# Fetching half of an expert's up weights, and all of its down weights, in transfers of 4 MB

## The chip, the cores and the metric

The kernel runs on one core of a Trainium2 chip. The metric is device time in microseconds, the median of several executions. The profile is that of one execution: the engines PE (TensorE; PEld is its weight load), DVE (VectorE), ACT (ScalarE), POOL (GpSimd) and SP (SyncE), and the core's 16 DMA engines. An instruction that issues a DMA appears under the name of its engine with a q (SPq, POOLq).

## The reference

A decoder block on 512 tokens of width 1024, float32. A convolution branch and a windowed attention branch are merged; then comes a mixture of experts, which this change is about, and a final RMSNorm:

```python
def moe_ffn(u, w_router, b_router, w_mlp1, b_mlp1, w_mlp2, b_mlp2):
    t = u.reshape(-1, D)
    logits = (t @ w_router + b_router).astype(F32)      # 32 experts
    top_val, top_idx = lax.top_k(logits, TOP_K)         # 4 of them per token
    gate = jax.nn.softmax(top_val, axis=-1)
    ...
    def expert_block(args):
        xb, e = args
        h = xb @ w_mlp1[e] + b_mlp1[e]                  # 1024 -> 2048, "up"
        glu, lin = jnp.split(h, 2, axis=-1)
        glu = jnp.minimum(glu, SWIGLU_LIMIT)
        lin = jnp.clip(lin, -SWIGLU_LIMIT, SWIGLU_LIMIT)
        a = glu * jax.nn.sigmoid(SWIGLU_ALPHA * glu) * (lin + 1)
        return a @ w_mlp2[e] + b_mlp2[e]                # 1024 -> 1024, "down"
    ...
    out = jnp.zeros((T, D), u.dtype).at[row_tok].add(ys * row_gate[:, None].astype(ys.dtype))
```

Each expert has 8 MB of up weights and 4 MB of down weights, 32 experts have 403 MB, and every one of them is read.

## The kernel before

Up to about 500 us of the span the kernel computes the two branches and the routing. Then every engine runs a loop over *pieces*. A piece is an expert with up to 96 of its tokens, in three groups of 32 (`NG`, `G`); here there are 32 pieces. A piece with more than 64 tokens works on three groups and is called *wide* in this document; one with fewer works on two and is called *narrow*. The list of pieces is made on the chip; as the trace shows it, the order is wide, narrow, narrow, then 13 times wide, narrow, then three narrow ones.

**Weights.** The up weights lie in one buffer `t.w1` of 64 KB per partition, as eight slices of 128 rows (`k` from 0 to 7); the down weights in one buffer `t.w2` of 32 KB per partition (`b` from 0 to 3). There is no second buffer: a slice is loaded for the next piece as soon as the present piece has used it. SP issues six transfers of 2 MB per piece, in this order: `w1` slices 0-1, 2-3, 4-5, 6-7 (L1006), `w2` halves 0-1 and 2-3 (L1009). Each has its own semaphore, and ahead of each SP waits until PE has used that part (`s_w1used`, four per piece; `s_w2used`, two per piece). In HBM each part is laid out so that a partition's 16 KB of it are contiguous.

**PE's work on a piece** (`work`, L1173 on; `up` L1136, `down` L1162): slices 0 to 3 for all groups, slice by slice, with the one-hot product that finds the tokens of a later piece between (L1111); the bias spread (L1120); slices 4 to 7 group by group, so that slices 4-5 and 6-7 come free only in the last group; turns of the activations (L1148, `turn_act`) and of the next piece's tokens (L1129, `turn`); then `down` for each group. PE waits for slices 0-1, 2-3, 4-5, 6-7 and for either half of the down weights separately, in the first group that needs each.

**The other engines.** DVE adds the bias and forms the SwiGLU of a group (`gated`, L1293 to L1302) with ACT's sigmoid (L1082), and copies the turned activations out (L1306); `down` of a group waits for that copy. ACT scales the result of `down` by the gate into `ysb` (L1094). POOL fetches the tokens of the piece after the next with an indirect DMA (the *gather*, L1029) and, when ACT has written the last group, writes `ysb` to `y_rows` in HBM with another (the *scatter*, L1053). In the next piece DVE waits until the scatter of the piece before has landed, and only then copies the new row numbers over the old ones (`sidx`, L1393); its next instruction is `gated` of group 0:

```python
            dve.wait_ge(t.s_scat, i * 16)
            dve.tensor_copy(t.sidx[:, :], t.srow[:, bass.ds(i, 1)]).then_inc(t.s_sidx, 1)
            for g in range(NG):
                gated(i, g, step, base)
```

SP's transfers go through DMA queue q1, POOL's gathers and scatters through q0; both run on the same 16 DMA engines.

Of the kernel before, what the change touches and what calls it, by code (L numbers as in the profile page):

```python
# [30 lines left out]
P = 128  # L31
D = 1024
SEQ = 512
TT = SEQ // P
KB = D // P
# [11 lines left out]
E = 32  # L47
# [3 lines left out]
NG = CAP // G  # L51
K_EACH = 4
PAIRS = KB // 2
FC = 256
LIMIT = 7.0
ALPHA = 1.702
# [115 lines left out]
def keep_running(pe, t, count):  # L172

    for _ in range(count):
        pe.matmul(t.bank[4][:, 0:FC], t.kf[:, K_ONE:K_ONE + P], t.b2[:, 0:FC], start=True, stop=True)

# [14 lines left out]
def program(nc, t, moe):  # L191
# [5 lines left out]
    with nc.Block() as block:  # L197

        @block.sync
        def _(sp):  # L200
            for q in range(4):
                sp.dma_start(t.xT[:, 2 * q:2 * q + 2, :], t.d_xT[:, 2 * q:2 * q + 2, :]).then_inc(t.s_xT[q], 16)

            for s in range(NSLOT):
                sp.dma_start(t.wring[:, s, :], t.d_dense[s]).then_inc(t.s_w[s], 16)
                if s == 1:
                    sp.dma_start(t.kf[:, :], t.d_kf).then_inc(t.s_kf, 16)
            with sp.Fori(1, C_KV // NSLOT) as r:
                for s in range(NSLOT):
                    sp.wait_ge(t.s_prod, (r - 1) * NSLOT + s + 1)  # L210
                    sp.dma_start(t.wring[:, s, :], t.d_dense[bass.ds(r * NSLOT + s, 1)].rearrange("a p n -> (a p) n")).then_inc(t.s_w[s], 16)
            for n in range(C_KV, C_GATE + NSLOT):
                if n not in SKIP:
                    if n - NSLOT not in SKIP:
                        sp.wait_ge(t.s_prod, used(n - NSLOT))
                    sp.dma_start(t.wring[:, n % NSLOT, :], t.d_dense[n]).then_inc(t.s_w[n % NSLOT], 16)
            with sp.Fori(C_GATE // NSLOT + 1, N_CHUNK // NSLOT) as r:
                for s in range(NSLOT):
                    sp.wait_ge(t.s_prod, (r - 1) * NSLOT + s - 1)
                    sp.dma_start(t.wring[:, s, :], t.d_dense[bass.ds(r * NSLOT + s, 1)].rearrange("a p n -> (a p) n")).then_inc(t.s_w[s], 16)  # L220

            sp.wait_ge(t.s_prod, used(C_WOUT - 1))
            sp.dma_start(t.h[:, :, :], t.d_x.rearrange("(a p) d -> p a d", p=P)).then_inc(t.s_x, 16)

            sp.wait_ge(t.s_merge, 2 * KB)
            for q in range(PAIRS - 1):
                sp.dma_start(t.w1[:, 2 * q:2 * q + 2, :], t.d_w1[0, q]).then_inc(t.s_w1[q], 16)
            for q in range(2):
                sp.dma_start(t.w2[:, 2 * q:2 * q + 2, :, :], t.d_w2[0, q]).then_inc(t.s_w2[q], 16)

            for j in range(TT):
                sp.wait_ge(t.s_u2, j + 1)
                sp.dma_start(t.d_u2[j * P:(j + 1) * P, :], t.u2[:, j, :]).then_inc(t.s_u2out, 16)
            moe["sync"](sp)
# [743 lines left out]
def mixture(nc, t):  # L978
# [14 lines left out]

    def moe_sync(sp):
        sp.wait_ge(t.s_u2out, 16 * TT)
        sp.dma_start(t.w1[:, KB - 2:KB, :], t.d_w1[0, PAIRS - 1]).then_inc(t.s_w1[PAIRS - 1], 16)
        sp.wait_ge(t.s_lists, 1)
        n = piece_count(sp)
        last = sp.value_load(t.lists[0:1, P + 1:P + 2], min_val=E - 1, max_val=E + MORE - 1)

        sp.dma_start(t.gfin[:, :], t.d_gfin.partition_broadcast(P)).then_inc(t.s_fin, 16)
        with sp.Fori(1, n) as i:
            e = expert_of(sp, i)
            for q in range(PAIRS):
                sp.wait_ge(t.s_w1used, i * PAIRS + (q + 1 - PAIRS))
                sp.dma_start(t.w1[:, 2 * q:2 * q + 2, :], t.d_w1[bass.ds(e, 1), q].rearrange("e p a n -> (e p) a n")).then_inc(t.s_w1[q], 16)  # L1006
            for q in range(2):
                sp.wait_ge(t.s_w2used, i * 2 + (q - 1))
                sp.dma_start(t.w2[:, 2 * q:2 * q + 2, :, :],  # L1009
                             t.d_w2[bass.ds(e, 1), q].rearrange("e p j a n -> (e p) j a n")).then_inc(t.s_w2[q], 16)  # L1010

        sp.wait_ge(t.s_scat, last * 16)
        for r in range(TOPK - 1):
            if r:
                sp.wait_ge(t.s_w1used, last * PAIRS + r)
            sp.dma_start(t.early[r], t.d_y4[:, :, r, :]).then_inc(t.s_early[r], 16)

        sp.wait_ge(t.s_sum, TT)
        sp.wait_ge(t.s_scat, n * 16)
        for j in range(TT):  # L1020
            sp.dma_start(t.u2[:, j, :], t.d_y4[:, j, TOPK - 1, :]).then_inc(t.s_hin[j], 16)
        for j in range(TT):
            sp.wait_ge(t.s_res, j + 1)
            sp.dma_start(t.out[j * P:(j + 1) * P, :], t.u2[:, j, :]).then_inc(t.s_out, 16)
        sp.wait_ge(t.s_out, 16 * TT)
# [33 lines left out]
    def moe_scalar(act):  # L1059
# [14 lines left out]
        with act.Fori(0, n) as i:  # L1074
# [3 lines left out]
            for half in range(2):  # L1078
                act.activation(t.b1[:, half * FC:(half + 1) * FC], bank[PY[half]][:, FC:], ACT.Copy).then_inc(t.s_b1, 1)  # L1079
            for g in range(NG):  # L1080
# [24 lines left out]
    def moe_tensor(pe):  # L1105
# [45 lines left out]
        def down(i, g, last):  # L1151

            pe.wait_ge(t.s_ae, i * NG + g + 2)
            pe.wait_ge(t.s_ysb, i * NG + (2 if g == 2 else 1))
            if g == 0:
                pe.wait_ge(t.s_b1, i * 2 + 2)
            for b in range(4):
                if g == 0 and b % 2 == 0:
                    pe.wait_ge(t.s_w2[b // 2], i * 16 + 16)
                for x in range(2):  # L1160
                    for c in range(4):
                        mm = pe.matmul(bank[PY[g % 2]][c * G:(c + 1) * G, 0:FC], t.aT[:, g, x, b * G:(b + 1) * G], t.w2[:, b, x, c * FC:(c + 1) * FC],  # L1162
                                       start=(b == 0 and x == 0), stop=(b == 3 and x == 1), tile_position=(0, c * G))
                if g == last and b % 2:
                    mm.then_inc(t.s_w2used, 1)
                if b == 2 and g < last:
                    turn_act(i, g + 1)
                    if g + 2 == NG - 1 and last < NG - 1:
                        after(t.s_at)
            if g < last:  # L1170
                mm.then_inc(t.s_y, 1)

        def work(i, groups):  # L1173

            last = groups - 1
            for k in range(K_EACH):
                if k % 2 == 0:
                    pe.wait_ge(t.s_w1[k // 2], i * 16 + 16)
                for g in range(groups):
                    mm = up(k, g)  # L1180
                if k % 2:
                    mm.then_inc(t.s_w1used, 1)
                if k == 1:
                    pe.wait_ge(t.s_slots, i + 3)
                    dispatch(i + 2)
            pe.wait_ge(t.s_ysb, i * NG + 1)
            spread_bias(i)
            for g in range(groups):
                if g == NG - 1:
                    pe.wait_ge(t.s_slots, i + 4)  # L1190
                    turn_act(i, 0)
                for k in range(K_EACH, KB):
                    if g == 0 and k % 2 == 0:
                        pe.wait_ge(t.s_w1[k // 2], i * 16 + 16)
                    mm = up(k, g)
                    if g == last and k % 2:
                        mm.then_inc(t.s_w1used, 1)
                if g < last:
                    mm.then_inc(t.s_up, 1)
            if groups < NG:  # L1200
                pe.wait_ge(t.s_slots, i + 4)
                after(t.s_up)
                turn_act(i, 0)
            turn(i + 1)
            down(i, 0, last)
            down(i, 1, last)
            if groups == NG:
                down(i, 2, last)
            else:
                after(t.s_y)  # L1210
# [21 lines left out]
        n = piece_count(pe)  # L1232
# [11 lines left out]
    def moe_vector(dve):  # L1244
# [40 lines left out]
        def gated(i, g, chain, base):  # L1285
# [3 lines left out]
            else:  # L1289
                dve.wait_ge(t.s_w1used, i * PAIRS + PAIRS)  # L1290
            if g == 0:
# [139 lines left out]
def build(nc, io):  # L1431
    with ExitStack() as ctx:
        t = Tensors()
# [30 lines left out]
        def sems(name, n):  # L1464
            return [sem(f"{name}_{i}") for i in range(n)]
# [207 lines left out]
        t.s_xT = sems("s_xT", 4)  # L1673
        t.s_w = sems("s_w", NSLOT)
        t.s_w1 = sems("s_w1", PAIRS)
        t.s_w2 = sems("s_w2", 2)
        t.s_early = sems("s_early", TOPK - 1)
        t.s_hin = sems("s_hin", TT)

# [37 lines left out]
def lay_out(a):  # L1717
# [6 lines left out]
    def by_channel(v):  # L1724
# [18 lines left out]
        "d_wr": a["w_router"][0].reshape(KB, P, E).transpose(1, 0, 2).reshape(P, KB * E),  # L1743
        "d_br": a["b_router"][0], "d_gfin": a["g_final"],
        "d_b2": np.tile(a["b_mlp2"][0], (TT, 1)), "d_b1": b1,
        "d_w1": a["w_mlp1"][0].reshape(E, PAIRS, 2, P, 2 * D).transpose(0, 1, 3, 2, 4),
        "d_w2": a["w_mlp2"][0].reshape(E, 2, 2, 2, P, D).transpose(0, 1, 4, 2, 3, 5),
    }


# [11 lines left out]
```

## Time and profile before

| | |
|---|---|
| median of three runs | 1530.13 us (1528.08 to 1532.41) |
| span of the profiled execution | 1526.3 us |
| mean granted TensorE clock | 0.980 |
| PE busy | 1392.7 us, 91% |
| DVE, ACT, POOL busy | 47%, 39%, 22% |
| moved by the DMA engines | 473.95 MB, mean 311 GB/s |
| the 192 transfers of weights, 2 MB each | median 21.0 us from issue to landing |

The profile gives the span of its execution, from the first to the last instruction, 3.8 us below the median of the runs. Busy shares are means over the whole program: in the first third PE, DVE and ACT share the work and the DMA engines are mostly idle; in the loop over the pieces PE and the DMA engines are both nearly always busy.

### The profile page before, as it was taken

How to read it: one execution, taken by the hardware profiler on the slowest of the kernel's cores; microseconds unless marked ns; L12 is line 12 of the kernel's file. 1: busy time of each engine (PE TensorE's matmuls, PEld its weight loads, DVE VectorE, ACT ScalarE, POOL GpSimd, SP SyncE). 2: the span in 40 equal slices, each digit the busy share in tenths (PEclk: the TensorE clock that was granted, in tenths of full speed). 3: DMA queues.
4: the chain of work that ended last, by engine and by line, in shares of the span. 5: the costliest groups of instructions: out<-in, count | busy, mean ns of one | idle time of the engine just before them, and what ended most of it. 6: DMA issues, size and time to landing. Idle time of an engine off the chain costs nothing.

```text
span 1526.3 us, 34263 instructions
## 1 busy us (share of the span) xinstructions
PE 1392.7 (91%) x12957; PEld 743.5 (49%) x12958; DVE 712.6 (47%) x1761; ACT 597.6 (39%) x1198; POOL 332.3 (22%) x222
## 2 busy tenths in 40 slices
PE   6999899899999889999999999999999999999882
PEld 4888776566777343344334333343333433434331
DVE  7999978887225532233233322332233322333237
ACT  4544445754226133334233333333333433334323
POOL 2778786411651000000000000000000000000000
PEclk9999999999999999999999999999999999999996
DMA  4322221111339699999999999999999999999996
GB/s 173 97 96 82 97 83 65 47 43 42 103 108 383 228 389 429 424 429 426 427 429 429 425 424 419 429 417 418 426 411 429 416 416 426 410 428 411 427 408 251
DMA packets 51522, 473.95 MB, mean 311 GB/s; under 512 B 9249, under 2 KB 9633, under 8 KB 26913
## 3 DMA queue, kind: packets, MB, share of 16 engines
q1 hardware_dynamic: 41856, 455.19, 72.5%
q0 software_dynamic: 8480, 16.79, 2.9%
q10 hardware_dynamic: 1152, 1.54, 0.3%
q8 instruction: 20, 0.33, 0.1%
q14 instruction: 14, 0.11, 0.0%
HBM read 470.34 MB, written 16.78 MB: 319 GB/s over the span
## 4 chain that ended last, share of the span: by engine, by line
PE 55%; DMA 25%; DVE 9%; issue 5%; POOL 3%; ACT 3%; DVEq 1%; SPq 0%; POOLq 0%; ACTq 0%
PE bank L1136 24%; DMA big<-in_d_w 23%; PE bank L1162 12%; PE bank L533 12%; DMA y_rows<-mix,sidx 2%; POOL ring_r L247 2%; DVE bank L803 1%; PE bank L1148 1%; PE bank L1129 1%; PE bank L642 1%; PE bank L655 1%; DVE negm L849 1%; PE bank L1120 1%; POOL big L259 1%; DVE sm L846 1%
## 5 line engine op out<-in xcount | busy, mean ns | idle before, releaser
L1136 PE MATMUL bank<-big,ring 128*32 128x512 f32 x4992 | 567.2, 600 | 47.8 <-DMA big<-in_d_w 28.9
L1136 PEld LDWEIGHTS bank<-big,ring 128*32 128x32 f32 x4992 | 151.7, 110 | 379.3 <-issue 331.6
L1162 PE MATMUL bank<-big,mix 128*32 128x256 f32 x4992 | 290.5, 382 | 12.1 <-DMA big<-in_d_w 12.0
L1162 PEld LDWEIGHTS bank<-big,mix 128*32 128x32 f32 x4992 | 163.7, 110 | 109.7 <-DMA big<-in_d_w 18.7
L1094 ACT ACTIVATE mix<-bank,sgate 32x256 f32<-32x256 f32 x384 | 178.4, 465 | 66.5 <-PE bank L1162 42.8
L1082 ACT ACTIVATE ring<-ring 128x256 f32<-128x256 f32 x96 | 40.0, 416 | 312.3 <-DVE ring L1295 312.3
L1029 POOL DMA_INDIRECT ring<-u_rows,gidx x34 | 34.4, 1011 | 559.3 <-PE bank L1129 545.7
L1079 ACT ACT_TABLE_LOAD x32 | 41.1, 1283 | 235.4 <-PE bank L1120 235.4
L533 PE MATMUL bank<-mix_r,sm_r 128*128 128x512 f32 x304 | 121.6, 400 | 7.5 <-POOL ring_r L247 7.5
L533 PE MATMUL bank<-mix_r,ring_r 128*128 128x512 f32 x320 | 124.6, 389 | 0.0
L533 PE MATMUL bank<-uT_r,sm_r 128*128 128x512 f32 x304 | 118.4, 390 | 0.0
L803 DVE SCALAR_TENSOR_TENSOR bank<-big,chan,bank 128x512 f32<-128x512 f32 x176 | 116.6, 749 | 0.0
L1053 POOL DMA_INDIRECT y_rows<-mix,sidx x32 | 30.0, 937 | 388.0 <-ACT mix L1094 388.0
L247 POOL TENSOR_TENSOR ring_r<-ring,sm_r 128x1024 fp32r<-128x1024 f32 x40 | 98.3, 2459 | 57.3 <-ACT sm_r L323 56.7
L1263 DVE COPY rowf<-bank 96x7 f32<-96x7 f32 x34 | 5.5, 160 | 200.4 <-PE bank L1111 200.4
L1306 DVE COPY mix<-bank 128x256 f32<-128x256 f32 x96 | 40.7, 424 | 122.1 <-PE bank L1148 122.1
L1293 DVE TENSOR_TENSOR ring<-bank,b 128x512 f32<-128x512 f32 x96 | 65.7, 685 | 44.1 <-PE bank L1136 43.3
L1277 DVE CAST lT_r<-kf 128x128 fp32r (+1 forms) x33 | 7.5, 227 | 158.3 <-PE bank L1120 145.5
L533 PEld LDWEIGHTS bank<-mix_r,sm_r 128*128 128x128 f32 x304 | 57.2, 188 | 22.3 <-issue 5.6
L533 PEld LDWEIGHTS bank<-mix_r,ring_r 128*128 128x128 f32 x320 | 60.1, 188 | 13.8 <-issue 1.7
L533 PEld LDWEIGHTS bank<-uT_r,sm_r 128*128 128x128 f32 x304 | 57.1, 188 | 12.1
L274 POOL TENSOR_TENSOR odd<-odd,angles 128x512 f32<-128x512 f32 x40 | 51.8, 1294 | 15.4 <-ACT angles L365 13.1
(304 smaller groups left out, 1723.9 us busy)
## 6 DMA issues: line engine op xcount, KB each, us to landing
big<-in_d_w SPq DMA_DIRECT2D x192, 2048.0 KB, 21.0
ring<-in_d_dense SPq DMA_DIRECT2D x66, 512.0 KB, 3.3
big<-y_rows SPq DMA_DIRECT2D x2, 2048.0 KB, 21.5
xT<-in_d_xT SPq DMA_DIRECT2D x4, 512.0 KB, 5.9
uT<-in_d_x SPq DMA_DIRECT2D x1, 2048.0 KB, 8.4
u_rows<-xT SPq DMA_DIRECT2D x4, 512.0 KB, 3.6
xT<-y_rows SPq DMA_DIRECT2D x1, 2048.0 KB, 14.8
xT<-y_rows SPq DMA_DIRECT2D x4, 512.0 KB, 5.4
```

Of the source, the lines that this page charges most:

```text
L247: pool.tensor_tensor(t.wlo[:, slot, :], t.wring[:, slot, :], hi.bitcast(F32), ALU.subtract).then_inc(t.s_wlo, 1)
L274: pool.tensor_tensor(t.odd[:, :], t.odd[:, :], t.xcos[:, x % 2, :], ALU.add).then_inc(t.s_third, 1)
L533: mm = pe.matmul(out, a, b, start=start and i == 0, stop=stop and i == 2)
L803: conv.add(dve.scalar_tensor_tensor(row if k == TAPS_V - 1 else acc, tap(k), weight(k), acc, ALU.mult, ALU.add))
L1029: pool.indirect_dma_start(out=t.xg[:, :], out_offset=None, in_=t.d_u2, in_offset=bass.IndirectOffsetOnAxis(ap=t.gidx[:, 0:1], axis=0), bou ...
L1079: act.activation(t.b1[:, half * FC:(half + 1) * FC], bank[PY[half]][:, FC:], ACT.Copy).then_inc(t.s_b1, 1)
L1082: act.activation(t.sig[:, g, :], t.hb[:, g, 0:FC], ACT.Sigmoid, scale=ALPHA).then_inc(t.s_sig, 1)
L1094: out = act.activation(t.ysb[slot, c * FC:(c + 1) * FC], bank[PY[g % 2]][c * G:(c + 1) * G, 0:FC], ACT.Copy, scale=t.sgate[slot, bass.ds(i ...
L1136: mm = pe.matmul(halves(bank[g][c * G:(c + 1) * G, :], FC), t.xe[:, k, PLACE[g]:PLACE[g] + G], cols, start=(k == 0), stop=(k == KB - 1), t ...
L1162: mm = pe.matmul(bank[PY[g % 2]][c * G:(c + 1) * G, 0:FC], t.aT[:, g, x, b * G:(b + 1) * G], t.w2[:, b, x, c * FC:(c + 1) * FC], start=(b ...
L1293: dve.tensor_tensor(t.hb[:, g, :], bank[g][:, :], t.b1[:, :], ALU.add).then_inc(t.s_hfree, 1)
L1306: dve.tensor_copy(t.aT[:, g, :, :], halves(bank[PT[g]][:, 0:2 * P], P)).then_inc(t.s_ae, 1)
```

## The change

The weights of slices 4 to 7 of the up matrix come in one transfer of 4 MB, and so do all down weights; slices 0-1 and 2-3 keep their 2 MB each. So a piece has four transfers, not six. The layout in HBM follows: each half of the up weights, and the down weights, have 32 KB contiguous per partition (a transfer of slices 0-1 takes 16 KB out of such a run). SP issues the second half of the up weights when PE has used slices 6-7 of the piece before, and the down weights when PE has used both halves. PE waits for the whole second half ahead of slice 4 and for all down weights ahead of `b` 0. The first piece's last 2 MB still come apart, with a semaphore of their own, which later pieces find already raised (`ALONE`).

```diff
             for q in range(PAIRS - 1):
-                sp.dma_start(t.w1[:, 2 * q:2 * q + 2, :], t.d_w1[0, q]).then_inc(t.s_w1[q], 16)
-            for q in range(2):
-                sp.dma_start(t.w2[:, 2 * q:2 * q + 2, :, :], t.d_w2[0, q]).then_inc(t.s_w2[q], 16)
+                sp.dma_start(t.w1[:, 2 * q:2 * q + 2, :], t.d_w1[0, q // 2, :, 2 * (q % 2):2 * (q % 2) + 2, :]).then_inc(t.s_w1[q], 16)
+            sp.dma_start(t.w2[:, :, :, :], t.d_w2[0]).then_inc(t.s_w2, 16)
...
-        sp.dma_start(t.w1[:, KB - 2:KB, :], t.d_w1[0, PAIRS - 1]).then_inc(t.s_w1[PAIRS - 1], 16)
+        sp.dma_start(t.w1[:, KB - 2:KB, :], t.d_w1[0, 1, :, 2:4, :]).then_inc(t.s_w1[PAIRS - 1], 16)
...
-            for q in range(PAIRS):
+            for q in range(2):
                 sp.wait_ge(t.s_w1used, i * PAIRS + (q + 1 - PAIRS))
-                sp.dma_start(t.w1[:, 2 * q:2 * q + 2, :], t.d_w1[bass.ds(e, 1), q].rearrange("e p a n -> (e p) a n")).then_inc(t.s_w1[q], 16)
-            for q in range(2):
-                sp.wait_ge(t.s_w2used, i * 2 + (q - 1))
-                sp.dma_start(t.w2[:, 2 * q:2 * q + 2, :, :],
-                             t.d_w2[bass.ds(e, 1), q].rearrange("e p j a n -> (e p) j a n")).then_inc(t.s_w2[q], 16)
+                sp.dma_start(t.w1[:, 2 * q:2 * q + 2, :],
+                             t.d_w1[bass.ds(e, 1), 0, :, 2 * q:2 * q + 2, :].rearrange("e p a n -> (e p) a n")).then_inc(t.s_w1[q], 16)
+            sp.wait_ge(t.s_w1used, i * PAIRS)
+            sp.dma_start(t.w1[:, 4:8, :], t.d_w1[bass.ds(e, 1), 1].rearrange("e p a n -> (e p) a n")).then_inc(t.s_w1[2], 16)
+            sp.wait_ge(t.s_w2used, i * 2)
+            sp.dma_start(t.w2[:, :, :, :], t.d_w2[bass.ds(e, 1)].rearrange("e p j a n -> (e p) j a n")).then_inc(t.s_w2, 16)
...
-                if g == 0 and b % 2 == 0:
-                    pe.wait_ge(t.s_w2[b // 2], i * 16 + 16)
+                if g == 0 and b == 0:
+                    pe.wait_ge(t.s_w2, i * 16 + 16)
...
-                        pe.wait_ge(t.s_w1[k // 2], i * 16 + 16)
+                        pe.wait_ge(t.s_w1[k // 2], 16 if k // 2 in ALONE else i * 16 + 16)
...
-        "d_w1": a["w_mlp1"][0].reshape(E, PAIRS, 2, P, 2 * D).transpose(0, 1, 3, 2, 4),
-        "d_w2": a["w_mlp2"][0].reshape(E, 2, 2, 2, P, D).transpose(0, 1, 4, 2, 3, 5),
+        "d_w1": a["w_mlp1"][0].reshape(E, 2, 4, P, 2 * D).transpose(0, 1, 3, 2, 4),
+        "d_w2": a["w_mlp2"][0].reshape(E, 4, 2, P, D).transpose(0, 3, 1, 2, 4),
```

## Rows read from the trace of the kernel before

**Rows 1.** Stretches (us): busy time and records of each engine, granted clock, DMA share, GB/s.

```profile
549.60:1492.00 942.40, 887.26 (x10244) 368.57 (x10236) 299.92 (x949) 332.40 (x699) 58.82 (x61) 0.99 1.00 422
570.00:580.00 10.00, 9.62 (x118) 3.83 (x107) 2.62 (x13) 5.26 (x12) 0.93 (x1) 1.00 1.02 434
590.00:600.00 10.00, 10.00 (x142) 6.29 (x143) 6.47 (x18) 3.52 (x10) 1.01 (x1) 0.83 1.00 427
```

**Rows 2.** SP's issues in order of time: start, us to the last one's end, line, count.

```profile
598.74 2.06 SPq L1009 DMA_DIRECT2D big<-in_d_w  x2
...
633.83 2.06 SPq L1009 DMA_DIRECT2D big<-in_d_w  x2
...
753.58 2.06 SPq L1009 DMA_DIRECT2D big<-in_d_w  x2
...
1190.86 2.06 SPq L1009 DMA_DIRECT2D big<-in_d_w  x2
...
1253.41 2.06 SPq L1009 DMA_DIRECT2D big<-in_d_w  x2
...
1404.22 2.06 SPq L1009 DMA_DIRECT2D big<-in_d_w  x2
...
1435.14 2.06 SPq L1009 DMA_DIRECT2D big<-in_d_w  x2
```

**Rows 3.** PE in order of time, a narrow and a wide piece: start, us, line, count, [idle before].

```profile
1192.94 3.64 PE L1136 MATMUL bank<-big,ring 128*32 128x512 f32 x32 [0.56 <-issue]
...
1208.05 0.44 PE L1148 MATMUL bank<-kf,mix 128*128 128x128 f32 x2
...
1212.18 1.07 PE L1162 MATMUL bank<-big,mix 128*32 128x256 f32 x16 [1.17 <-DMA big<-in_d_w]
...
1229.86 1.92 PE L1136 MATMUL bank<-big,ring 128*32 128x512 f32 x16
1233.32 5.36 PE L1136 MATMUL bank<-big,ring 128*32 128x512 f32 x48 [1.53 <-DMA big<-in_d_w]
1238.60 0.44 PE L1148 MATMUL bank<-kf,mix 128*128 128x128 f32 x2
...
1243.35 2.80 PE L1162 MATMUL bank<-big,mix 128*32 128x256 f32 x48
```

**Rows 4.** DMA in a stretch of 62 us of the loop: packets, queues (packets, MB, share), issues to landing.

```profile
DMA packets 2230, 26.14 MB, mean 422 GB/s; under 512 B 445, under 2 KB 445, under 8 KB 698
...
q1 hardware_dynamic: 1723, 25.10, 95.9%
q0 software_dynamic: 507, 1.04, 4.3%
...
y_rows<-mix,sidx POOLq DMA_INDIRECT x2, 9.6
```

**Rows 5.** Issue to landing: the last scatter; down weights issued at 1253, 633 and 541 us.

```profile
DMA to landing us min/median/max: 5.1/5.1/5.1
...
DMA to landing us min/median/max: 16.5/18.1/19.7
...
DMA to landing us min/median/max: 10.5/12.4/14.2
...
DMA to landing us min/median/max: 8.6/10.6/12.6
```

**Rows 6.** DVE in order of time, narrow piece, then wide piece.

```profile
1205.13 0.15 DVE L1393 CAST sidx<-srow 96x1 int32 x1 [2.78 <-DMA y_rows<-mix,sidx]
...
1207.15 0.43 DVE L1302 TENSOR_TENSOR mix<-mix,ring 128x256 f32<-128x256 f32 x1
...
1232.78 0.15 DVE L1393 CAST sidx<-srow 96x1 int32 x1 [1.66 <-DMA y_rows<-mix,sidx]
```

**Rows 7.** PE, and a stretch, in the narrow piece that follows a narrow one.

```profile
589.87 0.44 PE L1148 MATMUL bank<-kf,mix 128*128 128x128 f32 x2 [1.86 <-DVE mix L1302]
...
590.90 4.48 PE L1162 MATMUL bank<-big,mix 128*32 128x256 f32 x48
```

**Rows 8.** DMA of the first phase (60 to 200 us), where every weight packet holds 4 KB.

```profile
q1 hardware_dynamic: 3456, 12.58, 26.9%
```

More of the change, by code:

```diff
@@ L53 @@
 PAIRS = KB // 2
+ALONE = (3,)
 FC = 256
@@ L1193, in work @@
                     if g == 0 and k % 2 == 0:
-                        pe.wait_ge(t.s_w1[k // 2], i * 16 + 16)
+                        pe.wait_ge(t.s_w1[k // 2], 16 if k // 2 in ALONE else i * 16 + 16)
                     mm = up(k, g)
@@ L1675, in build @@
         t.s_w1 = sems("s_w1", PAIRS)
-        t.s_w2 = sems("s_w2", 2)
+        t.s_w2 = sem("s_w2")
         t.s_early = sems("s_early", TOPK - 1)
```

## The prediction, made before the changed kernel was run

> **What bounds the kernel now.** I read the stretches first. From 549.6 us, when the first down weights of the loop land, to 1492.0 us, when the last do, the 16 DMA engines are busy all the time and move 422 GB/s, while PE is busy for 887 of 942 us [rows 1]. Two engines are near their limit, so I looked for the one that sets the pace, and when. SP's issues tell it. From the down weights of one wide piece to those of the next but one, two pairs of a wide and a narrow piece, pass 753.58 - 633.83 = 119.75 us, 59.9 us a pair; later a pair takes 1253.41 - 1190.86 = 62.55 us, and over all 13 pairs the mean is (1404.22 - 598.74) / 13 = 61.96 us [rows 2]. PE's order of time says why. In the later pair PE waits twice for weights, 1.17 us ahead of the second down half in the narrow piece and 1.53 us ahead of slices 6-7 in the wide one [rows 3]. Without them the pair is 62.55 - 2.70 = 59.85 us, which is the early period. So a pair is 59.9 us of PE's chain or 62.55 us of transfers, whichever is longer. The kernel starts with weights ahead, uses that up, and then goes at the pace of the transfers. PE's chain has only 2.7 us to spare per pair.
>
> Then I read what else PE's chain needs. In the narrow piece DVE waits 2.78 us for the scatter of the piece before; 2.45 us after that wait ends, the last SwiGLU operation is done (1207.15 + 0.43 - 1205.13), and PE's turn follows at 1208.05, 0.47 us later [rows 3, 6]. So a scatter that lands later by more than about 0.4 us is late for PE. In the wide piece the wait ends at 1232.78, its group could be done 2.45 us later, at 1235.23, and PE's turn, at 1238.60, would be at 1237.07 without the 1.53 us of waiting: 1.8 us to spare [rows 3, 6]. One place shows such a lateness already: in the narrow piece that follows a narrow one, PE waits 1.86 us for DVE, and the 48 records behind it take 4.48 us at a lower granted clock, a third of that stretch at the lower of the two levels (1.2 instead of 2.4 GHz), where 48 take 2.80 us elsewhere [rows 1, 3, 7]. Such a stall costs 1.7 us more than its length.
>
> **The change, part by part.** *Two issues less per piece on SP*: SP waits for PE between its issues, so 0. *Same bytes*, in the same order: 0. *Later issue*: the second half of the up weights is issued when slices 6-7 are used, not 4-5, 16 records or 1.92 us later in the last group [rows 3]; the down weights when the second half is used, 2.06 us less one issue, some 1.7 us later [rows 2]. Behind them on SP only slices 0-1 of the next piece wait, issued 6 us after the down weights, so nothing is pushed. The later issue is hidden by the queue: with nothing ahead of it a transfer of the down weights lands after 8.6 us, in the pairs after 16.5, at the tightest place after 10.5 [rows 5]. So 8 us are spare, 2 at the tightest. Only the first one, issued at 541 us to an idle queue, moves the stream, by at most 1.7 us. *Later use*: PE needs 4 MB, not 2, ahead of slice 4 and of `down`, so where it waits for transfers it has 16 records of up or 32 of down (1.9 us each) still to do that it had done before. In the pairs this moves PE against the stream and does not lengthen the period; at the last piece it lengthens the end, by 1.9 us.
>
> *Longer packets*. This is the term that decides. In a stretch of 62 us, 2230 - 698 = 1532 packets are of 8 KB or more; with 25.10 MB they are the 16 KB runs of a partition, unsplit, and they take 0.959 x 16 x 62 / 1532 = 0.62 us each on their engine [rows 4]. The runs become 32 KB, so on 2/3 of the weights I expect packets of 1.24 us. Who waits behind them? The scatters. With weights beside it a scatter lands after 9.6 us, the last one, with none, after 5.1 [rows 4, 5]: 4.5 us, 7.3 packets of 0.62 us. In the same stretch q0 has 507 packets in four transfers, 507 / 4 / 16 = 7.9 per engine and transfer [rows 4]. So each small packet waits for about one weight packet. The Trainium skill says this of the chip ("DMA: Bandwidth & Descriptors", Queues, rings and completion order): an engine goes round between the rings that have work, and drains a whole packet before it switches. The rows agree for 16 KB; it speaks against longer packets.
>
> No packet of 32 KB is in this trace. Bounds for the delay e of a scatter: 0, if the hardware cuts the run into 16 KB or bounds what goes ahead by bytes; 4.5 us, if every small packet meets a packet twice as long. I take 2/3 of 4.5, 3.0 us, since 2/3 of the weights come so, less the share of time in which the queue is then dry (4%): 2.85 us. Narrow piece: 2.85 - 0.4 = 2.45 us of stall, longer than the 1.86 us behind which the clock fell, so 1.7 us more. Wide: 2.85 - 1.8 = 1.05 us. The pair: 59.9 + 2.45 + 1.7 + 1.05 = 65.1 us, which passes the transfers' 62.55. Against the mean of 61.96 that is 3.1 us, times 13 pairs 41 us. Piece 2, stalled already and at the low clock, takes 2.85 more. The three narrow pieces at the end go by the transfers, 30.9 us each (1435.14 - 1404.22) [rows 2]; PE's chain with the stall, about 24.3 + 1.86 + 2.85 = 29, stays under it. That leaves the 1.9 us of the last piece. Sum: 41 + 2.9 + 1.9 = 46 us. Against the span of 1526.3 us that is 1572; the runs' median stands 3.8 us above the span, so 1530.1 + 46 = 1576. With e = 4.5: 59.9 + 4.1 + 1.7 + 2.7 = 68.4, 84 us in the pairs, some 1620; with e = 2.4 and no lower clock the pair is 59.9 + 2.0 + 0.6 = 62.5 and costs nothing in the pairs, and this is the point from which it decides (1.4 with the lower clock). PE's gather of tokens is delayed as well, but is wanted a piece later.
>
> **The rivals.** *No change.* The 32 KB run goes as two packets, or a scatter is held up by less than 1.4 us. Then the stream sets the pace as before: 0 to 1.7 us at the head, 0 to 1.9 at the end: 1530 to 1534. For it: no row shows a packet over 16 KB. Against it: the 16 KB run is two slices of 8 KB merged to one.
>
> *Faster.* A longer packet carries less fixed time. In the first phase 3072 packets of 4 KB (12.58 MB) take 0.269 x 16 x 140 / 3072 = 0.196 us [rows 8]; with 0.62 us for 16 KB a straight line has 0.054 us of fixed time, and 32 KB would take 1.19 instead of 1.24 us: 4.4% on 2/3 of the weights, 2.9% of 942 us, 27 us as the far end. Against it: undisturbed stretches reach 434 GB/s now [rows 1], 0.60 us a packet, so part of the line is latency of the first phase; and it pays only if PE's chain, 59.9 us, isn't lengthened. I price it at 10 us: 1520. The Trainium skill's rule points here too ("SBUF — State Buffer", The DMA setup-cost knee: coalesce into the largest transfer, because of about 2 us fixed per transfer); by its figure 62 transfers fewer would save an estimated 124 us. The trace disagrees: in a filled queue the two down halves, issued 1.73 us apart, land 16.5 and 19.7 us after issue, so 4.9 us apart, which is 2.1 MB at 427 GB/s with no fixed time between them [rows 2, 5].
>
> *Slower by the waits alone.* If the queue ran dry at each merged transfer, every pair would pay the 1.7 to 1.9 us four times, about 7 us, 62.55 + 7 in place of 62.55: 90 us, 1620. It decides only where less than 2 us are spare at the issue; 8 are [rows 5].
>
> **How the numbers follow.** Scatters delayed enough to stall PE: 0.57. Slower by the waits: 0.06. No change: 0.22. Faster: 0.15. A run can tell 0.3%, 4.6 us, from no change. So faster 0.15, same 0.22, slower 0.63. The likeliest gives 1576 us; its own range, e from 1.8 to 4.5, is 1545 to 1620. For 8 in 10 the range must take in no change and part of the faster cases: 1524 to 1612.
>
> **What would show it.** Right: weight packets of 32 KB (some 1024 packets of weights in a 62 us stretch, not 1532); a scatter that lands after 12 to 14 us; PE waiting for DVE ahead of the turn (L1148) in every narrow piece, a few us; pairs of about 65 us; a DMA share under 1 in the loop; at the head down weights issued at 543, not 541 us. Wrong: scatters at 9.6 us, or late scatters with a pair still at 62.5 (PE's margins misread), or pairs under 62 us with over 425 GB/s.

## The result, and the profile after

| | before | changed |
|---|---|---|
| median | 1531.27 us (1528.08 to 1533.95, 4 runs) | 1571.38 us (1562.66 to 1573.21, 4 runs) |
| ratio, 95% interval | | 1.025, 1.022 to 1.028: slower |
| span of the profiled execution | 1526.3 us | 1569.1 us |
| mean granted TensorE clock | 0.980 | 0.965 |

The forecast was 1576 us, 46 more; the medians differ by 40.1, the spans by 42.8. The line numbers of the changed kernel's loop are 2 higher than before (L1148 is L1150, L1393 is L1395). First the loop as one stretch, and one pair of pieces, with the columns of [rows 1]:

```profile
549.00:1530.00 981.00, 905.19 (x10260) 378.00 (x10264) 300.30 (x950) 333.13 (x700) 59.21 (x61) 0.97 0.97 406
1223.50:1288.20 64.70, 60.48 (x688) 24.97 (x688) 19.64 (x62) 21.65 (x47) 3.87 (x4) 0.97 0.96 405
```

The DMA engines are no longer busy all the time: 0.97, where [rows 1] has 1.00, and 406 GB/s, not 422. The stream has stopped being the bound. SP's issues of the down weights give the pace, as in [rows 2]:

```profile
542.78 0.33 SPq L1012 DMA_DIRECT2D big<-in_d_w  x1
...
604.71 0.33 SPq L1012 DMA_DIRECT2D big<-in_d_w  x1
...
1223.20 0.33 SPq L1012 DMA_DIRECT2D big<-in_d_w  x1
...
1288.14 0.33 SPq L1012 DMA_DIRECT2D big<-in_d_w  x1
...
1443.89 0.33 SPq L1012 DMA_DIRECT2D big<-in_d_w  x1
```

The 13 pairs take (1443.89 - 604.71) / 13 = 64.55 us each, where they took 61.96. That is 33.7 of the 42.8 us. What PE waits for in a pair shows in its order of time (answers to [rows 3]):

```profile
1240.21 0.44 PE L1150 MATMUL bank<-kf,mix 128*128 128x128 f32 x2 [1.45 <-DVE mix L1304]
...
1269.94 0.41 PE L1150 MATMUL bank<-kf,mix 128*128 128x128 f32 x2 [2.22 <-DVE mix L1304]
1270.28 5.34 PE L1138 MATMUL bank<-big,ring 128*32 128x512 f32 x32
...
1276.36 2.80 PE L1164 MATMUL bank<-big,mix 128*32 128x256 f32 x48
```

No wait for weights is left. PE waits for DVE instead, 1.45 us in the narrow piece and 2.22 us in the wide one, and behind the second wait 32 records of `up` take 5.34 us, where 32 take 3.64 in other places: the lower clock again (the granted clock from 1267.7 to 1275.6 us is 0.78). The waits of the whole program, longest first (who, for whom: us, times, longest), say what DVE was waiting for:

```profile
DVE sidx L1395 <- DMA y_rows<-mix,sidx: 160.9, 30, 7.8
...
PE bank L1150 <- DVE mix L1304: 64.0, 30, 5.1
...
DVE rowf L1270 <- DMA ring<-u_rows,gidx: 37.5, 17, 3.9
```

Before, DVE's wait for the scatter was 79.6 us over the same 30 times, and PE's for DVE 2.2 us in all. The chain that ended last says the same by line. Its largest items had been PE's `up` with 24% and the transfers of weights with 23%, and the scatter had 2%; now the scatter has 24%. First before, then after:

```profile
PE bank L1136 24%; DMA big<-in_d_w 23%; PE bank L1162 12%; PE bank L533 12%; DMA y_rows<-mix,sidx 2%; POOL ring_r L247 2%; DVE bank L803 1%; PE bank L1148 1%; PE bank L1129 1%; PE bank L642 1%; PE bank L655 1%; DVE negm L849 1%; PE bank L1120 1%; POOL big L259 1%; DVE sm L846 1%
```

```profile
DMA y_rows<-mix,sidx 24%; PE bank L1164 18%; PE bank L534 11%; PE bank L1138 6%; ACT mix L1096 5%; PE bank L1150 2%; PE bank L1131 2%; POOL ring_r L248 2%; DVE ring L1295 1%; DVE bank L804 1%; DVE mix L1300 1%; DVE mix L1304 1%; PE bank L643 1%; PE bank L656 1%; DVE negm L850 1%
```

Then the packets, in the 65 us of a pair, and the scatters' time from issue to landing over the whole program (answers to [rows 4, 5]):

```profile
DMA packets 1654, 26.21 MB, mean 403 GB/s; under 512 B 375, under 2 KB 375, under 8 KB 630
...
q1 hardware_dynamic: 1151, 25.17, 92.0%
q0 software_dynamic: 503, 1.05, 4.1%
...
DMA to landing us min/median/max: 10.3/12.2/13.5
```

There are 1654 - 630 = 1024 packets of weights, not 1532: half of 16 KB, half of 32 KB. They take 0.92 x 16 x 65 = 957 us of engine time; with 0.62 us for each of the 512 short ones, a long one takes (957 - 317) / 512 = 1.25 us. So 32 KB go as one packet, twice as long. The scatter lands after 12.2 us, not 9.6.

### The profile page after: what moved, and what is told of

Same layout as the page of the kernel before. It is cut to its first block, busy times and chain, and to the rows that moved or that the text cites. A ratio compares the mean times of both kernels' runs of the same rounds, so it can differ in the third digit from the quotient of the medians.

```text
span 1569.1 us, 34045 instructions
## 1 busy us (share of the span) xinstructions
PE 1408.0 (90%) x12957; PEld 751.9 (48%) x12958; DVE 711.9 (45%) x1761; ACT 598.0 (38%) x1198; POOL 339.3 (22%) x222
## 4 chain that ended last, share of the span: by engine, by line
PE 44%; DMA 25%; DVE 12%; issue 8%; ACT 7%; POOL 3%; DVEq 1%; POOLq 0%; ACTq 0%
DMA y_rows<-mix,sidx 24%; PE bank L1164 18%; PE bank L534 11%; PE bank L1138 6%; ACT mix L1096 5%; PE bank L1150 2%; PE bank L1131 2%; POOL ring_r L248 2%; DVE ring L1295 1%; DVE bank L804 1%; DVE mix L1300 1%; DVE mix L1304 1%; PE bank L643 1%; PE bank L656 1%; DVE negm L850 1%
## 5 line engine op out<-in xcount | busy, mean ns | idle before, releaser
L1138 PE MATMUL bank<-big,ring 128*32 128x512 f32 x4992 | 576.5, 610 | 20.6 <-issue 20.6
L1138 PEld LDWEIGHTS bank<-big,ring 128*32 128x32 f32 x4992 | 155.5, 112 | 357.8 <-issue 352.9
L1096 ACT ACTIVATE mix<-bank,sgate 32x256 f32<-32x256 f32 x384 | 178.7, 465 | 66.4 <-PE bank L1164 42.7
L1055 POOL DMA_INDIRECT y_rows<-mix,sidx x32 | 36.7, 1145 | 377.2 <-ACT mix L1096 377.2
L1150 PE MATMUL bank<-kf,mix 128*128 128x128 f32 x156 | 34.9, 306 | 64.0 <-DVE mix L1304 64.0
L1395 DVE CAST sidx<-srow 96x1 int32 x32 | 4.8, 150 | 160.9 <-DMA y_rows<-mix,sidx 160.9
```

The lines of the kernel that those rows point to most:

```text
L1055: pool.indirect_dma_start(out=t.d_y, out_offset=bass.IndirectOffsetOnAxis(ap=t.sidx[:, 0:1], axis=0), in_=t.ysb[:, :], in_offset=None, bou ...
L1096: out = act.activation(t.ysb[slot, c * FC:(c + 1) * FC], bank[PY[g % 2]][c * G:(c + 1) * G, 0:FC], ACT.Copy, scale=t.sgate[slot, bass.ds(i ...
L1138: mm = pe.matmul(halves(bank[g][c * G:(c + 1) * G, :], FC), t.xe[:, k, PLACE[g]:PLACE[g] + G], cols, start=(k == 0), stop=(k == KB - 1), t ...
L1150: mm = pe.transpose(bank[PT[g]][:, x * P:(x + 1) * P], t.a[:, g, x * P:(x + 1) * P], ident)
```

## The experiments

Every kernel was timed on the same chip as the kernel before, whose median there was 1532.05 us in the first four and 1531.31 us in the others. The theory, *packets*: a scatter waits behind longer packets, DVE behind the scatter, PE behind DVE. The rival, *waits*: 4 MB are issued later and waited for whole.

**Merged transfers in packets of 16 KB** (`merged_16k`): the changed kernel, but with two runs of 16 KB per partition in the layout of before.

```diff
-            sp.dma_start(t.w2[:, :, :, :], t.d_w2[bass.ds(e, 1)].rearrange("e p j a n -> (e p) j a n")).then_inc(t.s_w2, 16)
+            sp.dma_start(t.w2[:, :, :, :].rearrange("p (q j) a n -> p q (j a n)", q=2), t.d_w2[bass.ds(e, 1)].rearrange("e q p j a n -> p (e q) (j a n)")).then_inc(t.s_w2, 16)
```

> The changed kernel with its four transfers per piece, its issues and its waits, but each 4 MB transfer reads two runs of 16 KB per partition from the layout of before, so that no packet is longer than 16 KB. Packets (a scatter waits behind longer packets and PE behind the scatter): the scatter lands after 9.5 to 9.8 us again, a pair of pieces takes 62.5 us late in the loop, and the time is 1530 to 1535 us. Waits (4 MB are issued later and waited for whole): the time stays at 1571 us. Layout in HBM alone can't be told apart from packets by this run.

1540.89 us (1533.75 to 1542.01), ratio 1.0059 [1.0042, 1.0076]. The trace is that of the shortest run, 1533.75 us. Packets in 63 us of the loop, scatters to landing, and the waits:

```profile
DMA packets 2200, 26.58 MB, mean 422 GB/s; under 512 B 388, under 2 KB 388, under 8 KB 641
...
DMA to landing us min/median/max: 5.8/9.9/10.7
...
PE bank L1164 <- DMA big<-in_d_w: 16.9, 15, 1.7
...
PE bank L1150 <- DVE mix L1304: 2.8, 3, 2.0
```

There are 2200 - 641 = 1559 packets of weights, as many as short ones give. With the same issues and waits and short packets, scatters land early, PE waits for weights again and hardly for DVE, and 30 of the 40 us are gone. The 9 that stay are more than was expected; a run below takes them up. The layout in HBM went back together with the packets; `after_sidx_late`, below, keeps both the layout and the long packets, and loses nothing.

**Only the down weights merged, only the up weights merged** (`down_only`, `up_only`): the kernel before with one half of the diff each.

> The kernel before, with only the down weights in one transfer of 4 MB. In the trace of the changed kernel both scatters land when the transfer of down weights that runs beside them ends, so packets: nearly the whole loss, scatters after 11.5 to 13.3 us, 1555 to 1571 us. Waits: about half of the loss, 1550 us, with PE waiting for down weights.

> The kernel before, with only the second half of the up weights in one transfer of 4 MB. Packets: the scatter of the wide piece meets a part of these, the other few of them: scatters after 9.6 to 11 us, 1530 to 1545 us. Waits: about half of the loss, 1550 us.

Down weights alone: 1572.44 us, 1.0264 [1.0247, 1.0282], the whole loss. Up weights alone: 1535.96 us, 1.0021 [1.0007, 1.0034], 3.9 us. Of the 8.9 us by which the span of its trace (1535.2 us) exceeds that of the kernel before, 2.6 are there at the end of the 13 pairs and 5.1 arise behind the loop, which the last runs below take up. Scatters of the first, then of the second:

```profile
DMA to landing us min/median/max: 10.3/12.0/13.5
```

```profile
DMA to landing us min/median/max: 9.5/10.1/11.3
```

The two halves are equal in bytes, in packet length and in the kind of wait, and differ in when they move. PE frees the down weights just before a piece ends, they are issued as the next begins, and the scatter of the piece that ended is issued 2.8 to 4.8 us later: it runs beside them for most of its time. In the changed kernel's pair the down weights issued at 1223.2 and 1249.1 us land at 1236.1 and 1267.3, the second behind up weights that land at 1256.5, and the scatters issued at 1226.0 and 1253.9 land at 1237.6 and 1267.2 (down weights, then scatters):

```profile
DMA to landing us min/median/max: 12.9/12.9/12.9
...
DMA to landing us min/median/max: 18.2/18.2/18.2
```

```profile
DMA to landing us min/median/max: 11.6/11.6/11.6
...
DMA to landing us min/median/max: 13.3/13.3/13.3
```

So *waits*, which foresaw a half for each, fails, and not every long packet costs anything. Nor does every late scatter: in a pair of `up_only` the wide piece's scatter is issued at 1225.5 us, beside the 4 MB of up weights, and lands after 11.3 us. PE doesn't wait for DVE there, since it waits for those same weights, which land at 1235.3:

```profile
1235.35 8.77 PE L1141 MATMUL bank<-big,ring 128*32 128x512 f32 x64 [3.06 <-DMA big<-in_d_w]
```

**The wait moved** (`after_sidx_late`): the changed kernel, packets of 32 KB, but DVE waits for the scatter behind group 1.

```diff
-            dve.wait_ge(t.s_scat, i * 16)
-            dve.tensor_copy(t.sidx[:, :], t.srow[:, bass.ds(i, 1)]).then_inc(t.s_sidx, 1)
             for g in range(NG):
...
                 turned(i, g)
+                if g == 1:
+                    dve.wait_ge(t.s_scat, i * 16)
+                    dve.tensor_copy(t.sidx[:, :], t.srow[:, bass.ds(i, 1)]).then_inc(t.s_sidx, 1)
```

> The changed kernel, in which DVE waits for the scatter of the piece before, and copies the row numbers, only behind group 1, not ahead of group 0. The packets stay at 32 KB. Packets: scatters still land after 11 to 13.5 us, PE no longer waits for DVE ahead of its turns, the pair falls back to the pace of the transfers, 62 to 62.6 us, and the time is 1531 to 1540 us. If the longer packets cost PE by another way than this wait, the time stays above 1550 us. Waits: 1571 us.

1532.59 us (1529.04 to 1533.12), 1.0 [0.999, 1.0009]. Scatters to landing, and waits:

```profile
DMA to landing us min/median/max: 5.8/13.7/14.3
...
PE bank L1164 <- DMA big<-in_d_w: 21.1, 16, 1.9
DVE rowf L1270 <- DMA ring<-u_rows,gidx: 17.4, 11, 3.8
```

The scatters land later still, now that the stream is full again (the DMA share from 605 to 1400 us is 1.00), and nobody waits for them; PE waits for weights. The whole loss goes through this one wait, so neither the long packets nor their layout slow the stream itself. DVE still waits for late gathers and that costs nothing measurable.

**The same move in the kernel before** (`before_sidx_late`), to see whether it gains by itself.

> The kernel before, in which DVE waits for the scatter behind group 1, not ahead of group 0. Packets: only the second narrow piece's stall of 1.86 us and its 1.7 us at the lower clock go, PE starts its pairs earlier, but the stream of transfers sets the pace: 1528 to 1532 us, no change.

1531.54 us, 1.0001 [0.999, 1.0012]: no change, the stream is the bound there. So moving the wait makes long packets harmless and gives nothing more; no version here beats the kernel before.

**Shorter packets** (`before_8k`): the kernel before with two runs of 8 KB per partition in each transfer.

```diff
-        "d_w1": a["w_mlp1"][0].reshape(E, PAIRS, 2, P, 2 * D).transpose(0, 1, 3, 2, 4),
+        "d_w1": a["w_mlp1"][0].reshape(E, PAIRS, 2, P, 2 * D),
```

> The kernel before with its six transfers, each read as two runs of 8 KB per partition (laid out by slice in HBM). Packets: the scatter lands 7.3 packets of about 0.31 us after its 5.1 us, so after 7.4 us, not 9.6, and DVE waits about 2 us less for it per piece. The pairs go by the transfers, so the time stays at 1528 to 1534 us, if a packet has no fixed time. If it has the 0.054 us of the line through packets of 4 KB and 16 KB, the stream is 8 to 9% longer: 1600 us. Waits: nothing changes, scatters at 9.6 us.

1545.45 us, 1.0097 [1.008, 1.0114]. Scatters to landing; then SP's issues of down weights in two of the last narrow pieces, which go by the stream:

```profile
DMA to landing us min/median/max: 5.1/7.7/8.8
```

```profile
1451.51 2.10 SPq L1009 DMA_DIRECT2D big<-in_d_w  x2
...
1482.92 2.10 SPq L1009 DMA_DIRECT2D big<-in_d_w  x2
```

The scatter lands after 7.7 us, where 7.4 was expected. The time rises, though, between the two expectations: a piece takes 31.41 us of stream, not 30.92 [rows 2], for 768 packets more, 48 per engine. That is an estimated 0.49 / 48 = 10 ns of fixed time per packet, not 54; the layout in HBM changed with the packets, so part of it may be the layout's.

**The end held** (`after_end_held`, `merged_16k_end_held`): in the changed kernel the last scatter's issue on POOL takes 7.83 us while DVE adds fetched rows (POOL, then DVE in order of time):

```profile
1540.66 7.83 POOL L1055 DMA_INDIRECT y_rows<-mix,sidx  x1 [12.46 <-ACT mix L1096]
```

```profile
1538.53 9.16 DVE L1410 TENSOR_TENSOR uT<-uT,big 128x1024 f32<-128x1024 f32 x8
```

The other scatters' issues take 0.93 us. In both kernels DVE now holds those eight additions until POOL has issued.

```diff
             dve.wait_ge(t.s_early[r], 16)
+            if r == 1:
+                dve.wait_ge(t.s_go, n * 2 + 1)
...
+        pool.sem_inc(t.s_go, 1)
         pool.wait_ge(t.s_gather, n * 16 + 32)
```

> The changed kernel, in which DVE holds its last eight additions of fetched rows until POOL has issued the last scatter. If that issue took 7.83 us, not 1.2, because DVE's additions ran beside it, it takes about 1 us again, the rows land some 5 us earlier and the time is 1565 to 1568 us, the loop as in the changed kernel. If DVE has nothing to do with it, 1571 us or some us more.

> The kernel with merged transfers in packets of 16 KB, with the same hold at the end. If the spread of that kernel's runs (1533.8 to 1542.0 us) and its place above the kernel before come from the last scatter's issue, all runs lie within 1531 to 1536 us. If the merged waits cost those us in the loop, it stays at 1541 us.

1566.13 us, 1.0226 [1.0204, 1.0247], and 1536.19 us (1532.0 to 1537.26), 1.0034 [1.0021, 1.0047]. In the first the issue is short again:

```profile
1541.79 0.93 POOL L1055 DMA_INDIRECT y_rows<-mix,sidx  x1 [10.77 <-ACT mix L1097]
```

Behind the loop the span now has 28.2 us, where the changed kernel had 33.4 and the kernel before 28.3. So some 5 us of the changed kernel's loss arise there, where DVE's additions hold up POOL. For `merged_16k` the medians say the same, 4.7 us; its own trace, of its shortest run, has an issue of 3.30 us and 29.1 us behind the loop. Traces of `down_only` and `up_only` have 7.83 us again, and with it go the 5.1 us of `up_only` behind the loop. The other 5 us of `merged_16k` stay with the hold, so they come from the merged issues and waits, which are all that is left of the change. In the trace with the hold, the 7.9 us by which its span exceeds that of the kernel before are all there at the end of the 13 pairs.

## Why the prediction came out, point by point

*The bound, and PE's 2.7 us to spare.* Right. Without PE's stalls the pair goes back to the stream (`after_sidx_late`), and without long packets too (`merged_16k`).

*Packets of 32 KB, one per partition, 1.24 us.* Right: 1024 packets of weights in a pair, 1.25 us each. By the Trainium skill ("DMA: Bandwidth & Descriptors", Queues, rings and completion order) an engine drains a whole packet before it turns to another ring; the traces agree, with scatters at 7.7, 9.6 and 12.2 us for 8, 16 and 32 KB.

*A scatter later by 2.85 us.* Right as a mean, not in its places. The medians differ by 2.6. In the pair shown, the scatter the narrow piece waits for landed after 11.6 us, 2.0 later, and the one the wide piece waits for after 13.3, 3.7 later. The 2/3 was the wrong reason: the `down_only` run shows that what counts is not the share of long packets but that the down weights move beside the scatter.

*The stalls: 2.45 us and 1.7 us of lower clock in the narrow piece, 1.05 in the wide one.* The sum, 5.2 us, was near: 1.45 + 2.22 + 1.7 = 5.4. The places were exchanged: the wide piece has the longer wait and the lower clock. The margins held: 2.0 - 0.4 = 1.6 and 3.7 - 1.8 = 1.9 us, so the sum is right because two errors in e, one each way, cancel. The pair took 64.55 us, forecast 65.1; the 13 pairs 33.7 us, forecast 41.

*Piece 2, 2.9 us, and the head, 1.7 at most.* By the release of piece 2's second down half the changed kernel is 604.71 - (598.74 + 1.73) = 4.2 us late; PE's wait for DVE there is 3.56 us, 1.7 more than in [rows 7], where 2.85 were forecast. How the rest divides was not tried.

```profile
594.18 0.44 PE L1150 MATMUL bank<-kf,mix 128*128 128x128 f32 x2 [3.56 <-DVE mix L1304]
```

*The end, 1.9 us.* This step failed. From that point to PE's end behind the pairs (1443.89 to 1535.67 us, before 1405.95 to 1497.99) the changed kernel takes 91.8 us, the one before 92.0: PE waits for DVE, and so for scatters, in the last pieces too, not for weights, so there is no wait for a whole transfer to lengthen:

```profile
1464.27 0.69 PE L1150 MATMUL bank<-kf,mix 128*128 128x128 f32 x2 [5.07 <-DVE mix L1304]
...
1495.07 0.44 PE L1150 MATMUL bank<-kf,mix 128*128 128x128 f32 x2 [4.62 <-DVE mix L1304]
```

The prediction had put PE's chain there at 29 us, under the transfers' 30.9, with a stall of 1.86 + 2.85 us and nothing for the lower clock that it charges elsewhere. The stall was about that long, but the 48 records behind these two waits take 3.83 and 4.03 us instead of 2.80, and the pieces 31.2 and 30.5 us. And a term was missing: behind the loop the span has 33.4 us, not 28.3, which `after_end_held` puts down to DVE's additions beside POOL's last issue. The total, 4.2 + 33.7 - 0.3 + 5.1 = 42.7, came near 46 by luck in part: pairs forecast 7 us too long stood against 5 us that nobody had foreseen.

*The rivals.* No change: excluded by the packets of 32 KB and the scatters' delay. Faster: the fixed time is 10 ns per packet, so 256 packets fewer per piece, 16 per engine, save some 0.16 us of 30.9, an estimate from the 8 KB run; in `after_sidx_late` the last pieces take 30.75 to 30.83 us. Slower by the waits: 90 us were priced, and there are about 5 (`merged_16k_end_held`), more than the 0 to 3.6 of the no-change case. They are there by the end of the pairs; whether the later issue makes them or the wait for the whole transfer wasn't tried.

## What to carry to other kernels

The length of a bulk transfer's packets was a latency for the scatters beside it here: for a small transfer of your own take the landing time with and without the stream, divide the difference by a packet's time, and look who waits for the landing. Ask which transfer moves at that moment, not which share of all bytes has long packets, and whether the engine behind that wait would be waiting for something else anyway. Where a loop's engine has 2 to 3 us to spare in 62, find the waits whose margins are under that, and move them behind work that doesn't need them before changing what they wait for.

## What the runs showed of the hardware that was not expected

An indirect DMA's issue on POOL took 7.83 us, until just behind the end of DVE's run of eight additions with two operands in SBUF, and 0.93 us with these held back. The Trainium skill ("SBUF — State Buffer", Who interferes with whom) says that such an instruction of DVE contends with one of GpSimd that reads SBUF; the traces agree as far as the hold shows, and this issue reads its row numbers from there; which of its accesses waits, no run shows. In the trace of the kernel before, the last issue took 1.24 us beside four such additions, and in those of `merged_16k` and `after_sidx_late` it took 3.30 and 3.35 us and ended while the additions still ran, so it doesn't always last as long.

A fixed time of 10 ns per packet, the estimate above, is about 1.6% of one of 16 KB. It shows only where the stream is the bound: 14 us in the 8 KB run.
